# A hybrid attention/mLSTM block on eight cores: start-up loads, split order and warm-up rearranged

### What is the reference?

```python
h = rms_norm(x, norm_mix_g)                      # x: (1, 512, 1024)
proj = h @ w_in                                  # q,k,v attention | q,k,v,o mLSTM | i,f gates | two branch gates
qa, ka = rope(q_a, positions), rope(k_a, positions)
y_attn = moba_attention(qa, ka, va) @ w_branch_attn
qm, km = silu(causal_dwconv([q_m, k_m]))
hm = mlstm_chunkwise(qm, km, v_m, i_m + i_bias, f_m + f_bias)
y_mlstm = (rms_norm(hm) * sigmoid(o_m)) @ w_branch_mlstm
x = x + (sigmoid(g_a) * y_attn + sigmoid(g_m) * y_mlstm) @ w_out
u = causal_dwconv(rms_norm(x) @ w_up); gate, up = split(u)
x = x + (silu(gate) * up) @ w_down               # d_ff 2816
return rms_norm(x)
```

### Which lines change?

The positions (as bits) and the inverse frequencies are packed into `params`, and their two loads are gone. ScalarE runs a one-element Sqrt on `dummy` before it waits for anything but `eps`. The gate weights' load is issued before the second half of the transposed input; VectorE scales them before the angles, and `gates_if` waits for the input's loads and no longer for its low parts. The warm-up has 11 matmuls in place of 8. Tile 1 is split in four quarters by ScalarE and VectorE, and TensorE waits for a quarter at a time. `BY_POOL`, `UPPER_AT` and `LOWER_AT` have new values.

```diff
@@ -60,7 +60,7 @@
 KC = CHUNK // BW
 N_HI = 4
 X_SLOTS, H_SLOTS = 2, 4
-WARM_UP = 8
+WARM_UP = 11
 SWAP_BANK = 7
 UP_BANKS = 6, 7, 0, 1
 LEAD, LATE_LEAD = 4, 6
@@ -71,7 +71,9 @@
 PAR_CF = PAR_CM + TAPS_M * 2 * MH
 PAR_IF = PAR_CF + TAPS_F * 2 * NF
 PAR_SUM = PAR_IF + 2
-NPAR = PAR_SUM + F_ROW + MH
+PAR_POS = PAR_SUM + F_ROW + MH
+PAR_INV = PAR_POS + NT + 1
+NPAR = PAR_INV + HALF
 
 KV = ("VM", "KM", "KA", "VA")
 SUBS = 8 * len(KV)
@@ -164,16 +166,16 @@
 
 
 
-BY_POOL = [4, 7, 8, 10, 13, 14, 16, 18, 28, 31, 33, 44, 48, 49, 51]
+BY_POOL = [7, 8, 9, 10, 11, 12, 15, 28, 31, 33, 42, 44, 46, 50, 51]
 BY_VECTOR = [n for n in range(SPLIT) if n not in BY_POOL]
 
 
-UPPER_AT = [10, 12, 14, 15, 17, 19, 26, 37, 37, 37, 39, 39, 42, 44, 50, 52, 58, 58, 61, 62, 66, 70, 82, 85, 87,
-            89, 89, 94, 97, 97, 97, 100, 100, 101, 103, 103, 105, 106, 106, 106, 107, 109, 109, 111, 111, 113,
-            115, 116]
-LOWER_AT = [1, 15, 19, 24, 24, 27, 28, 42, 43, 50, 51, 51, 55, 57, 67, 67, 67, 73, 75, 78, 80, 89, 91, 92, 96,
-            96, 97, 101, 101, 104, 104, 104, 104, 104, 105, 106, 108, 108, 108, 108, 109, 113, 114, 116, 119,
-            126, 126, 130]
+UPPER_AT = [13, 13, 15, 18, 19, 24, 27, 35, 38, 38, 38, 38, 39, 44, 50, 53, 55, 58, 62, 65, 69, 69, 83, 86, 88,
+            91, 91, 91, 92, 93, 95, 97, 101, 101, 101, 102, 105, 105, 105, 108, 111, 111, 112, 112, 116, 121,
+            122, 122]
+LOWER_AT = [15, 15, 18, 41, 46, 46, 46, 46, 46, 46, 46, 46, 49, 51, 54, 59, 64, 64, 75, 76, 78, 78, 89, 91, 95,
+            96, 97, 99, 101, 105, 106, 106, 106, 106, 106, 109, 109, 109, 111, 111, 115, 116, 116, 122, 123,
+            123, 129, 129]
 
 
 def tiles_at(place, at):
@@ -254,7 +256,7 @@
     return out
 
 
-def build(nc, xT, x_tok, x_own_in, pos, inv_freq, params, g_final, w_if, key_mask, valid, w, out):
+def build(nc, xT, x_tok, x_own_in, params, g_final, w_if, key_mask, valid, w, out):
     plan = plan_banks()
     ctx = ExitStack()
     with ctx:
@@ -363,7 +365,7 @@
         at_e = region(TR)
         mask_st, em = small("mask_st", [P, NQ]), place("em", [P, MH, NQ], F32, at_e)
         par = small("par", [P, NPAR])
-        pos_i, pos_f, invf = small("pos_i", [P, NP_], I32), small("pos_f", [P, NP_]), small("invf", [P, HALF])
+        pos_f, invf = small("pos_f", [P, NP_]), par[:, PAR_INV:PAR_INV + HALF]
         ones_r, carry, nm = small("ones_r", [MH, 1]), small("carry", [MH, 4]), small("nm", [MH, 2, NQ])
         qT_hi, qT_lo = small("qT_hi", [P, 4, NQ], F32R), place("qT_lo", [P, 4, NQ], F32R, at_e)
         nmax, rsum, rinv = small("nmax", [NQ, AH]), small("rsum", [NQ, AH]), small("rinv", [NQ, AH])
@@ -419,14 +421,14 @@
         w_loaded = [sem(f"w_loaded{s}") for s in range(len(slots))]
         x_loaded = [sem(f"x_loaded{c}") for c in range(KC + 1)]
         xt_loaded, xown_loaded, gf_loaded, x2_moved = sem("xt_loaded"), sem("xown_loaded"), sem("gf_loaded"), sem("x2_moved")
-        par_loaded, wif_loaded, pos_loaded, mask_loaded, valid_loaded = (
-            sem("par_loaded"), sem("wif_loaded"), sem("pos_loaded"), sem("mask_loaded"), sem("valid_loaded"))
+        par_loaded, wif_loaded, mask_loaded, valid_loaded = (
+            sem("par_loaded"), sem("wif_loaded"), sem("mask_loaded"), sem("valid_loaded"))
         eps_ready, ident_ready, masks_ready, rowc_ready = (
             sem("eps_ready"), sem("ident_ready"), sem("masks_ready"), sem("rowc_ready"))
         hi_ready, half_used = sem("hi_ready"), sem("half_used")
         lo_ready, lo_ready_pool = sem("lo_ready"), sem("lo_ready_pool")
         w0_loaded = [sem(f"w0_loaded{b}") for b in range(KC)]
-        w0_hi, w0_lo = sem("w0_hi"), sem("w0_lo")
+        w0_hi, w0_lo, w1_hi, w1_lo = sem("w0_hi"), sem("w0_lo"), sem("w1_hi"), sem("w1_lo")
         h_hi_ready, h_lo_ready, hown_ready = sem("h_hi_ready"), sem("h_lo_ready"), sem("hown_ready")
         wif_ready = sem("wif_ready")
         root_ready, rstd_ready, half_ready = sem("root_ready"), sem("rstd_ready"), sem("half_ready")
@@ -538,8 +540,8 @@
                 sp.dma_start(x_win[:, k, :], xT[:, k, :]).then_inc(x_loaded[k], 16)
                 part = slice(k * BW, (k + 1) * BW)
                 sp.dma_start(raw(0)[:, part], w[0][:, part]).then_inc(w0_loaded[k], 16)
+            sp.dma_start(wif[:, :, :], w_if).then_inc(wif_loaded, 16)
             sp.dma_start(x_win[:, KC:KT, :], xT[:, KC:KT, :]).then_inc(x_loaded[KC], 16)
-            sp.dma_start(wif[:, :, :], w_if).then_inc(wif_loaded, 16)
             load(1)
             sp.dma_start(xt[:, :, :], x_tok).then_inc(xt_loaded, 16)
             sp.dma_start(x_own[:, :], x_own_in).then_inc(xown_loaded, 16)
@@ -610,8 +612,8 @@
             steps = Steps(act, act_step)
             link = steps.link
             act.dma_start(par[:, :], params).then_inc(par_loaded, 16)
-            act.dma_start(pos_i[:, :], pos).then_inc(pos_loaded, 16)
-            act.dma_start(invf[:, :], inv_freq).then_inc(pos_loaded, 16)
+            act.wait_ge(eps_ready, 1)
+            act.activation(dummy[:, 0:1], eps[:, :], ACT.Sqrt)
 
             def split_hi(n):
 
@@ -643,7 +645,12 @@
                     block_of = slice(k * BW, (k + 1) * BW)
                     act.wait_ge(w0_loaded[k], 16)
                     act.activation(hi(0)[:, block_of], raw(0)[:, block_of], ACT.Copy).then_inc(w0_hi, 1)
-            split_hi(1)
+
+            act.wait_ge(w_loaded[slot_of[1]], loads_into(1))
+            for k in range(KC):
+                block_of = slice(k * BW, (k + 1) * BW)
+                act.activation(hi(1)[:, block_of], raw(1)[:, block_of], ACT.Copy).then_inc(
+                    w1_hi if k < KC - 1 else hi_ready, 1)
 
             act.wait_ge(eps_ready, 1)
             act.wait_ge(xt_loaded, 16)
@@ -879,11 +886,10 @@
 
             def raw_angles():
 
-                dve.wait_ge(pos_loaded, 32)
-                link(dve.tensor_copy(pos_f[:, :], pos_i[:, :]))
+                link(dve.tensor_copy(pos_f[:, :], par[:, PAR_POS:PAR_POS + NP_].bitcast(I32)))
                 link(dve.tensor_tensor(ang.rearrange("p (t c) -> p t c", t=NP_),
                                        pos_f[:, :].unsqueeze(2).to_broadcast([P, NP_, HALF]),
-                                       invf[:, :].unsqueeze(1).to_broadcast([P, NP_, HALF]), ALU.mult))
+                                       invf.unsqueeze(1).to_broadcast([P, NP_, HALF]), ALU.mult))
                 link(dve.tensor_scalar(t0, ang, 4097.0, None, ALU.mult))
                 link(dve.tensor_tensor(t1, t0, ang, ALU.subtract))
                 link(dve.tensor_tensor(a_hi, t0, t1, ALU.subtract))
@@ -909,6 +915,10 @@
             for k in range(KT):
                 if k == KC:
 
+                    dve.wait_ge(wif_loaded, 16)
+                    dve.tensor_tensor(wif[:, :, :], wif[:, :, :],
+                                      par[:, PAR_G1:PAR_G1 + KT].unsqueeze(2).to_broadcast([P, KT, QUAD]), ALU.mult).then_inc(
+                                          wif_ready, 1)
                     raw_angles()
                 dve.wait_ge(h_hi_ready, k + 1)
                 dve.scalar_tensor_tensor(hT_lo[:, k, :], x_win[:, k, :], par[:, PAR_G1 + k:PAR_G1 + k + 1],
@@ -919,15 +929,18 @@
                     dve.wait_ge(w0_hi, k + 1)
                     dve.tensor_tensor(lo(0)[:, block_of], raw(0)[:, block_of], hi(0)[:, block_of].bitcast(F32),
                                       ALU.subtract).then_inc(w0_lo, 1)
-            dve.wait_ge(wif_loaded, 16)
-            dve.tensor_tensor(wif[:, :, :], wif[:, :, :],
-                              par[:, PAR_G1:PAR_G1 + KT].unsqueeze(2).to_broadcast([P, KT, QUAD]), ALU.mult).then_inc(
-                                  wif_ready, 1)
             c1, c2, c3, c4 = split_12bit(1.0 / TWO_PI, 4)
             link(dve.tensor_scalar(acc, a_hi, c4, None, ALU.mult))
             link(dve.tensor_scalar(t0, a_lo, c3, None, ALU.mult))
             link(dve.tensor_tensor(acc, acc, t0, ALU.add))
-            split_lo(1)
+            for k in range(KC):
+                block_of = slice(k * BW, (k + 1) * BW)
+                if k < KC - 1:
+                    dve.wait_ge(w1_hi, k + 1)
+                else:
+                    dve.wait_ge(hi_ready, 1)
+                dve.tensor_tensor(lo(1)[:, block_of], raw(1)[:, block_of], hi(1)[:, block_of].bitcast(F32),
+                                  ALU.subtract).then_inc(w1_lo if k < KC - 1 else lo_ready, 1)
             for part, c in ((a_hi, c3), (a_lo, c2)):
                 link(dve.tensor_scalar(t0, part, c, None, ALU.mult))
                 link(dve.tensor_tensor(acc, acc, t0, ALU.add))
@@ -1350,7 +1363,7 @@
 
                 u, half, m = i // 8, i % 8 // 4, i % 4
                 load, tag = (KV[u], 0, half), (KV[u], m)
-                wh, wl = weights(load)
+                wh, wl = weights(load) if i != KC else [blocks(part) for part in (hi(1), lo(1))]
                 if i < KC:
 
```

(14 more changed lines are left out.)

### Where does the old version spend its time?

The page is one execution under the profiler, slowest core; times in us unless marked ns, Lnnn a source line. Parts: engine busy times, 40 slices in busy tenths (PEclk is TensorE's granted clock), DMA queues, the critical chain, the costliest instruction groups (busy, mean ns, idle before and its releaser), DMA issues.

```text
span 293.9 us, 4504 instructions; the slowest of 8 cores (285.1 to 293.9 us)
## 1 busy us (share of the span) xinstructions
PE 270.2 (92%) x1323; PEld 180.6 (61%) x1323; DVE 202.2 (69%) x358; ACT 182.7 (62%) x265; POOL 92.0 (31%) x48
## 2 busy tenths in 40 slices
PE   5397969999999989999999999999999999999980
PEld 4284847588668868878755675565566665663320
DVE  0458756689876577735848989966599986775523
ACT  0725399554427376837389878537999699824313
POOL 1000027209601500496060000944400338950003
PEclk9699995999979999999999999999999999999996
DMA  6999980409660303079199999999999999999901
GB/s 72 246 346 301 337 331 36 143 7 391 206 255 2 143 11 132 3 278 421 30 328 308 334 309 345 294 348 334 343 338 309 382 330 326 350 344 361 402 25 36
DMA packets 11446, 72.29 MB, mean 246 GB/s; under 512 B 1557, under 2 KB 1813, under 8 KB 3231
## 3 DMA queue, kind: packets, MB, share of 16 engines
q1 hardware_dynamic: 10991, 71.86, 72.2%
q10 hardware_dynamic: 432, 0.15, 0.3%
HBM read 71.48 MB, written 0.26 MB: 244 GB/s over the span
## 4 chain that ended last, share of the span: by engine, by line
PE 66%; DVE 11%; DMA 9%; issue 5%; SPq 5%; ACT 2%; POOLq 1%; DVEq 0%; POOL 0%; ACTq 0%
PE ps L1329 12%; PE ps L1324 12%; PE ps L1325 12%; DMA w_slot<-w 9%; PE ps L1553 7%; PE ps L1299 6%; PE ps L1300 5%; PE ps L1301 5%; PE ps L1336 2%; SPq L538 2%; DVE cacc L1048 2%; ACT ps L703 1%; DVE w_lo L519 1%; PE ps L1510 1%; PE ps L1496 1%
## 5 line engine op out<-in xcount | busy, mean ns | idle before, releaser
L598 POOL TENSOR_TENSOR w_lo<-w_slot,w_hi 128x1024 fp32r<-128x1024 f32 x30 | 83.7, 2818 | 131.9 <-ACT w_hi L624 131.9
L624 ACT ACTIVATE w_hi<-w_slot 128x2048 fp32r<-128x2048 f32 x51 | 96.2, 1917 | 20.9 <-DMA w_slot<-w 9.6
L519 DVE TENSOR_TENSOR w_lo<-w_slot,w_hi 128x2048 fp32r<-128x2048 f32 x36 | 83.5, 2342 | 3.8 <-ACT w_hi L624 1.8
L1324 PE MATMUL ps<-w_hi,h_hi 128*66 128x512 f32 x136 | 53.9, 397 | 0.1
L1325 PE MATMUL ps<-w_lo,h_hi 128*66 128x512 f32 x136 | 53.5, 394 | 0.0
L1329 PE MATMUL ps<-w_hi,h_lo 128*66 128x512 f32 x136 | 37.0, 394 | 0.0
L1299 PE MATMUL ps<-hT_hi,w_hi 128*128 128x512 f32 x64 | 27.3, 426 | 1.8 <-ACT vm L675 1.8
L1300 PE MATMUL ps<-hT_lo,w_hi 128*128 128x512 f32 x64 | 27.0, 422 | 0.0
L1301 PE MATMUL ps<-hT_hi,w_lo 128*128 128x512 f32 x64 | 26.8, 419 | 0.0
L1324 PEld LDWEIGHTS ps<-w_hi,h_hi 128*66 128x66 f32 x136 | 18.6, 137 | 12.7 <-issue 1.4
L1247 DVE SCALAR_TENSOR_TENSOR cv<-ps,par,cv 128x64 f32<-128x64 f32 x88 | 18.9, 276 | 10.8 <-ACT cv L817 9.5
(11 more groups left out here) (259 smaller groups left out, 383.1 us busy)
## 6 DMA issues: line engine op xcount, KB each, us to landing
w_slot<-w SPq DMA_DIRECT2D x62, 1024.0 KB, 13.5
xt<-x_tok SPq DMA_DIRECT2D x1, 2048.0 KB, 20.5
x_win<-xT SPq DMA_DIRECT2D x4, 256.0 KB, 8.9
w_slot<-w SPq DMA_DIRECT2D x4, 256.0 KB, 8.8
x_win<-xT SPq DMA_DIRECT2D x1, 1024.0 KB, 11.5
x_own<-x_own SPq DMA_DIRECT2D x1, 264.0 KB
x<-x_own SPq DMA_DIRECT2D x1, 264.0 KB
gF<-g_final SPq DMA_DIRECT2D x1, 256.0 KB, 11.3
```

Of the source, the lines that this page charges most:

```text
L519: eng.tensor_tensor(lo(n), raw(n), hi(n).bitcast(F32), ALU.subtract).then_inc(done, 1)
L598: ins = pool.tensor_tensor(lo(n)[:, cols], raw(n)[:, cols], hi(n)[:, cols].bitcast(F32), ALU.subtract)
L624: act.activation(hi(n), raw(n), ACT.Copy).then_inc(hi_ready, 1)
L1324: pe.matmul(dst, hi(k), wh[:, k, :], start=first and k == 0, stop=False)
```

### What were the times without the change?

| | |
|---|---|
| median of 3 runs | 296.06 us (294.33 to 296.4) |
| profiled execution's own time | 295.47 us |
| span of the profiled core (core 5, slowest of 8) | 293.9 us (cores 285.1 to 293.9) |
| busy: PE / DVE / ACT / POOL | 270.2 / 202.2 / 182.7 / 92.0 us |
| the core's DMA | 72.29 MB, mean 246 GB/s |
| chain that ended last | PE 66%, DVE 11%, DMA 9%, issue 5%, SPq 5% |

### What happened to the run time?

The edit cost 1.3% of the run time.

The changed kernel takes 299.79 us (median of 4, 296.96 to 311.82), beside 295.39 us for the kernel before (4 runs): the ratio is 1.013, 95% interval 1.0082 to 1.0177. Run again later beside the experiments it took 300.02 us against 296.14 us, ratio 1.0108 (1.0064 to 1.0153). It is slower by about 1.1 to 1.3%. Medians cover all executions and ratios leave out those in which one die ran at a lower clock, so a ratio can differ from the quotient of two medians; the ratio decides.

What follows compares the result with a forecast made beforehand. Where the change acts, the kernel was taken as bound first by loads, then by ScalarE's order, with TensorE busy afterwards. 296.1 less 0.4 (x_own and start) less 0.9 (fewer waits and clock) gave 294.8 us, range 291.5 to 298.0.

Steps and rivals of the forecast that it cites:

- the new places of the splits: After the half-clock stretch at 44 us, with TensorE busy without a break: they remove 1 us of waiting at most, can add some.
- six tiles in a row on GpSimd, about 299 us: Tiles 7 to 12, two halves of 2.8 us each; TensorE waiting for two gives about 299 us; slower by over 1%: 0.12.
- That TensorE would end its first value product 2 to 3 us sooner and could not use it: Start-up: the product leaves its banks only through ScalarE, which waits for x_own until 33.88 us; TensorE resumes at 44.08 us.
- Removing the wait for the second weight tile by quarters: First value product: splitting the second tile by quarters removes about the 1.59 us TensorE waits at 28.92 us for w_lo.
- The time at half clock ahead of the squares: Start: three extra warm-up matmuls fill part of TensorE's 6.03 us gap; the clock may be full a microsecond sooner.
- The early table load: Before the first weight split: taking the 1.28 us table load off that path returns about 0.3 to 0.5 us.
- The 1.3 us of the sum: Whole kernel: 0.4 us less for x_own and start, 0.9 us less for fewer waits and clock.

### Why was the prediction wrong?

The forecast was 294.8 us, 1.3 us under the kernel before; the changed kernel took 299.79 us, a ratio of 1.013. The main cause: the change moves the low part of one weight tile (the second half of the mLSTM query projection) from GpSimd to VectorE, behind the gates' rows (VectorE's work on the input and forget gates), and TensorE stands about 3 us for it on every core. With that tile alone put back, the changed kernel took 294.84 us, 0.9977 of the kernel before (0.9945 to 1.001), where the change itself took 300.02 us beside it, 1.0108 (1.0064 to 1.0153). The same tile moved alone in the kernel before gave 1.0045 (1.0007 to 1.0083), as much as all new lists together (1.0038).

- **The step that failed: the new places of the splits were said to take away 1 us of waiting at most and perhaps to add some, and the sum has no cost for them.** Where TensorE is busy without a break, it was taken as bound by its own work, and the cost of a moved split was left out of the sum. A full TensorE only shows that every split came in time. The tile's low part was ready at 53.3 us for a use at 56.2 us, 3 us of slack, and the new place used up that and more: on the slowest core of the changed kernel it was ready at about 60.7 us for a use at 57.8, TensorE stood 3.05 us, and then ran at half clock until about 65 us. From the gates matmul (the one that ends in the gates' rows) to the decay matmul (the first that uses the result of those rows) the eight cores' mean went from 29.3 to 33.4 us. The half clock is 1.5 us of it: on the two cores that kept the full clock it was 32.3 us, on the others 33.7 to 33.9. In the next stage 1.3 us came back; TensorE's later wait there (0.6 to 1.1 us) and the half clock behind it are gone. The diff and the trace before gave this away: the first entries of the two place lists and the 4 missing from GpSimd's list, and GpSimd splitting that tile from 47.6 us, while VectorE stands 4.4 us for the gates.
- **VectorE paces this stage, which the prediction did not see.** From the gates' first row over the key convolutions to the output gate (`osig`) TensorE waited only 0.6 to 1.1 us before, so the chain looked free; in truth it had no slack at all. (In the changed kernel this wait is zero, because TensorE itself is late.) With the tile split earlier on VectorE, ahead of the gates' rows, the 3.05 us wait was gone and TensorE waited 3.8 to 7.3 us for the output gate instead, on all cores but one: 298.38 us, 1.0052. There the rows began 0.7 to 2.3 us late and ran into a split on GpSimd that held VectorE up by another 2.1 to 4.3 us.
- **The strongest way to slower, "six tiles in a row on GpSimd, about 299 us", had nearly the right time and the wrong cause, so its time is luck.** The kernel that keeps those six and puts only the one tile back took 294.84 us, 0.9977 of the kernel before.
- **That TensorE would end its first value product 2 to 3 us sooner and could not use it: this held, with a smaller gain.** The last matmul of that product starts at 35.4 us in the mean of eight cores where it started at 36.9 (35.2 and 37.4 us over all traces with the new and with the old start-up). The input's own rows (`x_own`), ScalarE's squares and the norm set when TensorE goes on: the squares start at 30.5 us against 30.9, the norm follows about 7.3 us behind them in both kernels, and TensorE's idle time in front of it grew from 0.9 to 2.1 us. The gates matmul starts at 47.7 us against 48.0; over all traces it is 47.7 to 48.3 us with the new start-up and 47.2 to 48.0 us with the old one.
- **Two of the reasons for that gain did not show as told.** Removing the wait for the second weight tile by quarters, taken as 1.59 us, left it at 1.2 us in the mean against 1.1 before. The time at half clock ahead of the squares, said to shrink by perhaps 1 us, is 3.8 us in the mean in both. The early table load was turned into waiting for the first weights at once (0.55 to 1.31 us on the slowest core of each kernel). The load took 1.28 us in the kernel before; the Trainium skill (ScalarE: Activation LUTs, "What ACT_TABLE_LOAD costs") gives about 1283 ns for the load itself and about 2.66 us with the drain behind it, and the trace agrees with the first figure.
- **The 1.3 us of the sum (0.4 for the start and the input's own rows, 0.9 for fewer waits and clock) was not seen, and not excluded.** With the old lists and all start-up changes the kernel took 296.2 us, 0.9983 of the kernel before (0.9947 to 1.002): 0.5 us less, anything from 1.6 us less to 0.6 us more. One thing works against a gain: between the squares and the gates matmul TensorE is at half clock for 3.8 to 5.1 us in the mean of eight cores in the five traces with the new start-up, and for 1.3 to 3.0 us in the three with the old one. The longer wait for the norm goes with this; that it is the cause was not tried by itself.

Open is why the one tile costs 1.3% in the changed kernel and 0.45% in the kernel before. The stage where it acts does not show it: from the gates to the attention values the tile adds 2.8 and 3.4 us in two traces of the changed kernel (113.1 to 116.0 and 116.5) and 2.5 us in the kernel before (113.2 to 115.7), where all new lists together add 2.9 us (116.1). Squares to gates take 17.2 to 17.6 us with the new start-up and 16.3 to 17.1 us with the old one, and whether that makes up the rest was not tried.

### What carries over to other kernels?

Where a list of places moves many small pieces at once, take each entry near the start by itself: who makes the piece, when it is used, how long it was ready before. An engine that is idle while it waits for a result is not free behind that result; give the piece to the engine that has nothing after it. A saving ahead of a wait that another chain ends, here a load and a norm, here mostly lengthened that wait: the first value product ended 1.5 us sooner, TensorE stood 1.2 us longer for the norm, and the start-up changes alone showed no gain beyond the interval.

### What did the runs show of the hardware that was not expected?

VectorE and GpSimd held each other up. In the kernel that split the tile earlier on VectorE (one core), a scan of 4x512 took 3.52 us (61.62 to 65.14) and a tensor_scalar of 4x66 took 2.15 us (65.25 to 67.40), where they take 1.27 and 0.18 us in the kernel before. GpSimd's first subtraction ended at 64.07 us, and the scan 1.07 us behind it; GpSimd's second took 3.32 us (64.03 to 67.34) where the first took 2.41, and the tensor_scalar ended 0.06 us behind it. That added 4.2 us to the chain that TensorE waited for. On four other cores one instruction was held up (a tensor_tensor of 4x66 took 2.33 to 2.45 us instead of 0.22), on one none, and TensorE's wait went with it: 1.0 us with none, 3.8 to 3.9 with one, 6.1 to 7.3 with two. A tiny instruction can pay for nearly all of the other engine's large one. The Trainium skill (SBUF — State Buffer, "SBUF: two separate sides") says that GpSimd and a VectorE instruction in a two-port mode, or one with two SBUF inputs against a GpSimd instruction that reads SBUF, share a pair of ports under an exclusive lock: whichever starts first keeps it for its whole instruction, and the other waits. The trace agrees.

A split of a whole tile on VectorE has the same size before and after the change but takes 8% longer in the mean (2342 to 2539 ns on the slowest cores). The two traces, all eight cores, show why. A split that starts while none of GpSimd's is running takes 2.28 to 2.29 us in both kernels. One that starts while GpSimd's is running takes 2.90 us in the mean before (31 of 288 splits) and 3.45 us after (54 of 280). These longer splits cost no time that could be measured: the kernel with only the one tile put back has them too (2526 ns in the mean), at 0.9977 of the kernel before.
